# Turning a prompt's keys for their store by 32x32 block transposes on VectorE, stored in runs of 128 bytes

### Which function is being tuned?

```python
h = rms_norm(x, g_norm)
z = einsum('bsd,de->bse', h, w_in)            # 512 prompt and 8 sample tokens, 7168 columns
qd, kd, vd, gd, qw, kw, vw, gw, qm, gm = split(z)
od = diff_attn(qd, kd, vd)                    # 4 heads, two key halves of 128 each, values of 256
ow = dilated_attn(qw, kw, vw)                 # 4 heads of 128
om = memory_attn(qm, mk, mv)                  # 256 memory tokens, 4 heads of 128
cat = concat(rms_norm(od) * silu(gd), ow * silu(gw), om * silu(gm))
y = rms_norm(x + cat @ w_out, g_final)
return (y, ...,
        kd as k_diff_prompt,                  # (1, 1, 512, 4, 2, 128)
        kw as k_win_prompt,                   # (1, 1, 512, 4, 128)
        ...)
```

### What does the change do?

For the twelve `kd` and `kw` tiles the job "nat" is gone from the plan, and with it TensorE's four transposes, the use of `t_ps` and ScalarE's copy. A job "flip" stands in their place, one slot after the tile is done: VectorE transposes each 32x32 block of `kT` in its place, from SBUF to SBUF, into `k_nat`. In `k_nat` partition 32q + i then holds, for token 32t + i, the features 32q to 32q + 31. SyncE stores that in four transfers, one for each q, whose DRAM side is in runs of 32 floats, 128 bytes. VectorE, not ScalarE, now waits for the store of the tile before. The memory keys and the values are turned as before.

```diff
+SQUARED = ('kd', 'kw')
+SQ_SIDE = 32
@@ plan()
-        if kind in ("mk", "mv", "kd", "kw", "vd", "vw"):
+        if kind in SQUARED:
+            put(s + 1, "flip", n, 0.65)
+        elif kind[0] == "m" and n < FIRST_IN or kind in ("kd", "kw", "vd", "vw"):
             put(s + (6, 3)[n] if n < 2 else s + (2 if n < FIRST_IN else 1), "nat", n)
...
+KEYS = [n for n, t in enumerate(TILES) if t[0] in ("kd", "kw")]
+
+def keys_stored(i):
+    first = len(NAT_K) - len(KEYS)
+    return 16 * min(i, first) + 16 * (P // SQ_SIDE) * max(i - first, 0)
...
+        out_blocks = {
+            "kd": k_diff_prompt.rearrange("a b (t i) h c (q j) -> q i (a b t) (h c) j", i=SQ_SIDE, j=SQ_SIDE),
+            "kw": k_win_prompt.rearrange("a b (t i) h (q j) -> q i (a b t) h j", i=SQ_SIDE, j=SQ_SIDE),
+        }
@@ SyncE
+                    if kind == "flip" and TILES[what][0][0] == "k":
+                        tile_kind, h, c = TILES[what]
+                        j = 2 * h + c if tile_kind == "kd" else h
+                        sp.wait_ge(s_kflip, KEYS.index(what) + 1)
+                        for q in range(P // SQ_SIDE):
+                            src = k_nat[q * SQ_SIDE:(q + 1) * SQ_SIDE, 0:SEQ].rearrange("p (t d) -> p t d", d=SQ_SIDE)
+                            sp.dma_start(out_blocks[tile_kind][q, :, :, j, :], src).then_inc(s_kout, 16)
@@ VectorE
+            def flip(n):
+                kind, h, c = TILES[n]
+                wait_tile(dve, n)
+                if kind[0] == "k":
+                    dve.wait_ge(s_kout, keys_stored(NAT_K.index(n)))
+                    nc.vector.transpose(k_nat[:, 0:SEQ], kT_t[:, key_slot(kind, h, c), 0:SEQ]).then_inc(s_kflip, 1)
```

More of the change, by code:

```diff
@@ L671, in hybrid_decoder @@
         s_osq, s_orstd = sem("o_squares"), sem("o_rstd")
+        s_kflip = sem("k_blocks_turned")
         s_kout, s_vout = sem("k_stored"), [sem("v_stored0"), sem("v_stored1")]
@@ L1000, in _ @@
             sp.wait_ge(s_yout, 16 * (2 * NBLK + 1))
-            sp.wait_ge(s_kout, 16 * len(NAT_K))
+            sp.wait_ge(s_kout, keys_stored(len(NAT_K)))
             sp.wait_ge(s_mvout, 16 * H)
@@ L1416, in part_copy @@
                 if k == 0:
-                    act.wait_ge(s_kout, 16 * len(NAT_K))
+                    act.wait_ge(s_kout, keys_stored(len(NAT_K)))
                 else:
@@ L2098, in slot @@
                         evac(what)
+                    elif kind == "flip":
+                        flip(what)
                     elif kind == "mem":
```

### What does the profiler show before the change?

One profiled execution on the slowest core, in us unless ns is written; L12 is line 12 of the kernel. 1 busy time (PEld: TensorE's weight loads), 2 busy tenths in 40 slices (PEclk: granted clock), 3 DMA queues, 4 the chain that ended last, 5 costly groups with the idle time before them and its releaser, 6 DMA issues.

```text
span 1024.2 us, 24053 instructions
## 1 busy us (share of the span) xinstructions
PE 1001.9 (98%) x8103; PEld 982.1 (96%) x8103; DVE 724.6 (71%) x2687; ACT 441.4 (43%) x1169; POOL 55.6 (5%) x122
## 2 busy tenths in 40 slices
PE   7899999999999999999999999999999999999995
PEld 7899999999999999999999999999999999999995
DVE  5683267677788877778777667577774786588874
ACT  5673222322333333443343544325565365545552
POOL 0100000000000000000000001000000100000002
PEclk9999999999999999999999999999999999999998
DMA  8864289988878877776866686899661524234424
GB/s 271 276 183 120 65 248 268 291 260 249 253 219 265 253 234 230 229 218 206 247 198 182 190 256 191 227 284 279 193 196 55 157 77 150 94 103 145 124 84 167
DMA packets 254522, 203.33 MB, mean 199 GB/s; under 512 B 12481, under 2 KB 207671, under 8 KB 253751
## 3 DMA queue, kind: packets, MB, share of 16 engines
q1 hardware_dynamic: 253934, 200.67, 65.7%
q10 hardware_dynamic: 464, 1.12, 0.3%
HBM read 189.98 MB, written 11.76 MB: 197 GB/s over the span
## 4 chain that ended last, share of the span: by engine, by line
PE 91%; DMA 2%; DVE 2%; ACT 2%; issue 2%; POOL 0%; DVEq 0%; SPq 0%; POOLq 0%; ACTq 0%
PE z L1101 71%; PE z L1127 8%; PE o_ps L1197 2%; PE s_ps L1160 2%; PE t_ps L1147 2%; DMA w_raw<-in_w_mem_kv_dram 2%; PE t_ps L1187 1%; PE s_ps L1165 1%; PE o_ps L1202 1%; DVE w_lo L1685 1%; PE s_ps L1033 1%; PE o_ps L1206 1%; PE o_ps L1246 1%; ACT w_hi L1355 1%; DMA pages<-in_cache_mem_k_dram 1%
## 5 line engine op out<-in xcount | busy, mean ns | idle before, releaser
L1101 PE MATMUL z<-act_hi,w_hi 128*128 128x260 f32 (+1 forms) x2048 | 442.1, 292 | 1.1 <-DVE w_lo L1685 1.1
L1101 PE MATMUL z<-act_hi,w_lo 128*128 128x260 f32 (+1 forms) x2048 | 423.1, 283 | 0.0
L1101 PE MATMUL z<-act_lo,w_hi 128*128 128x260 f32 (+1 forms) x2048 | 422.2, 283 | 0.0
L1101 PEld LDWEIGHTS z<-act_hi,w_hi 128*128 128x128 f32 x2048 | 322.2, 189 | 7.3 <-issue 2.8
L1101 PEld LDWEIGHTS z<-act_lo,w_hi 128*128 128x128 f32 x2048 | 320.7, 189 | 0.0
L1101 PEld LDWEIGHTS z<-act_hi,w_lo 128*128 128x128 f32 x2048 | 320.3, 189 | 0.0
L1685 DVE TENSOR_TENSOR w_lo<-w_raw,w_hi 128x512 fp32r<-128x512 f32 x302 | 207.2, 688 | 134.7 <-ACT w_hi L1355 133.7
L1355 ACT ACTIVATE w_hi<-w_raw 128x512 fp32r<-128x512 f32 x302 | 186.3, 626 | 201.6 <-PE z L1101 173.6
L1874 DVE CUSTOM_DVE_ANT_0 pages<-pages,q_bc 128x128 f32<-128x128 f32 x640 | 144.5, 288 | 23.0 <-DMA pages<-in_cache_k_win_dram 14.1
L1903 DVE SCALAR_TENSOR_TENSOR v_acc<-pages,dec_a,v_acc 128x256 f32<-128x256 f32 x224 | 94.5, 479 | 1.9 <-DMA pages<-in_cache_v_diff_dram 1.8
L1482 ACT ACTIVATE probs<-probs,st_n 128x128 f32<-128x128 f32 (+3 forms) x48 | 26.8, 558 | 80.1 <-DVE st_n L1813 79.6
(11 more groups left out here) (236 smaller groups left out, 1123.3 us busy)
## 6 DMA issues: line engine op xcount, KB each, us to landing
w_raw<-in_w_in_dram SPq DMA_DIRECT2D x224, 256.0 KB, 4.5
pages<-in_cache_k_diff_dram SPq DMA_DIRECT2D x128, 256.0 KB, 4.9
pages<-in_cache_v_diff_dram SPq DMA_DIRECT2D x128, 256.0 KB, 3.8
w_raw<-in_w_out_dram SPq DMA_DIRECT2D x64, 256.0 KB, 2.9
w_raw<-in_w_mem_kv_dram SPq DMA_DIRECT2D x32, 256.0 KB, 6.1
cat<-in_x_prompt_dram SPq DMA_DIRECT2D x8, 1024.0 KB, 7.9
q_bc<-q_rows_dram SPq DMA_DIRECT2D x32, 256.0 KB, 6.6
pages<-in_cache_mem_k_dram SPq DMA_DIRECT2D x16, 256.0 KB, 6.5
```

Source lines behind the costliest of these rows:

```text
L1101: last = nc.tensor.matmul(zb[:, bank, 0:b - a], lhs[:, w], rhs[:, kt, a:b], start=(kt == 0 and m == 0), stop=(kt == KT - 1 and m == 2))
```

### What were the times without the change?

| what | value |
|---|---|
| time, median of 3 | 1023.28 us (1022.29 to 1024.01) |
| profiled execution, span | 1024.2 us |
| TensorE busy | 1001.9 us (98%), granted clock full in nearly all of the span |
| VectorE busy | 724.6 us (71%) |
| ScalarE busy | 441.4 us (43%) |
| DMA | 254522 packets, 203.33 MB, mean 199 GB/s; the queue that carries nearly all: 65.7% of 16 engines |
| chain that ended last | PE 91%, DMA 2%, DVE 2%, ACT 2%, issue 2% |

### What was expected?

The prediction took TensorE to bound the kernel where the change acts. From 1023.3 us it took 5.3 us of turns and added back 1 us for window-key waits, giving 1019.0 us, range 1016 to 1030.

### Faster or slower?

The edit cost 0.78% of the run time.

The changed kernel took 1030.87 us (median of 6 runs, 1026.40 to 1034.02), the kernel before beside it 1022.58 us. The ratio is 1.0078 (95% interval 1.006 to 1.0096): slower by 0.8%. The profiled execution took 1031.67 us, span 1029.9.

A forecast was written before the change was run, and what follows sets the result against it.

The forecast's parts named there:

- TensorE's turns go, 5.3 us off the path: Key turn on TensorE: removing 48 transposes, 0.44 us for each of twelve tiles, takes 5.3 us off the path.
- VectorE's transposes cost 0.7 us each and nothing on the path: Key turn on VectorE: twelve added transposes at 0.7 us each, 8 us, off the path at 62 to 73% busy.
- Short packets cost the page's mean of 42 ns, 48 us of all engines in all: Key stores: 2048 packets of 128 bytes at 42 ns take 5.4 us of all engines per tile, not 1.3; 48 in all.
- the landing of the stores: Key stores on the DMA engines: landing, 4.9 us at the median, should grow to 8 to 10 us.
- The store becomes four issues, 1.3 us more on SyncE: SyncE's queue: four store issues instead of one, at 0.43 us each, about 1.3 us more.
- worst case: Key stores: packets at twice the mean, late weights, TensorE starved some 12 us, 1030 us; slower by over 0.2% had chance 0.28.
- The window keys are the weak place, through VectorE waiting for the store: Window key tiles: VectorE takes over ScalarE's store waits of 2.4 to 5.1 us; 1 us of the gain lost.
- The other side: Key stores: 11 us of engines per tile, VectorE stands 6 us or more, 1030 us; slower by over 0.2% had chance 0.28.

### Why was the prediction wrong?

The main cause: the store of a key tile as 2048 packets of 128 bytes holds SyncE's queue. From the store's begin to the end of the next issue it takes 2.5 to 6.9 us, 56 us over the twelve tiles, where it took 1.0 to 2.3 us and 14 us. The weights and cache pages, which SyncE issues behind the store in program order, come late, and TensorE, which stood 0.9 us between 180 and 720 us, stands 11.1 us. With the transposes kept on VectorE and the store put back to runs of 512 bytes the kernel took 1021.97 us, against 1030.87 us for the change: in this kernel the store's form costs 9 us, and the rest of the change, without it, is a gain of 1.4 us. With the keys still turned on TensorE the same short runs cost 4.9 us (1028.27 us against 1023.40), so about 4 of the 9 us come only where the two parts of the change meet. What makes them is open.

**TensorE's turns go, 5.3 us off the path.** They went: TensorE's share of the work fell by 48 matmuls. But the step from "off the path" to "off the time" was too large. With the long store the gain was 1.4 us. In the traced execution of that kernel, the slowest of ten, TensorE reached a turn of the memory attention early and waited 2.96 us there where it had waited 0.68, because VectorE was waiting for a page of memory keys. Around the stand TensorE was granted the lower clock for a while, about 1.4 us more, and at 620 to 720 us it stood another 2.5 us where it had stood 0.2. The chain of waits said what bound each stretch with TensorE as late as it was, not with TensorE 3.5 us earlier.

**VectorE's transposes cost 0.7 us each and nothing on the path.** They took 703 ns. That they did not make the kernel slower than before, with long stores, is shown by the kernel of 1021.97 us, which has them all. How much of the gain they ate, and how much the 68 jobs did that the plan moved by a slot to make room for them, was not tried. The Trainium skill (VectorE: DVE Perf Modes, "The three transpose paths") says that VectorE turns only 32x32 blocks, each by itself. The kernel is written so: the runs of its store are one row of such a block, 32 floats. No run here tries a larger block.

**Short packets cost the page's mean of 42 ns, 48 us of all engines in all.** Too much by five times. The queue's packets took 10 us more of all engines (65.7% of 1024.2 us against 66.3% of 1029.9 us). The mean of 42 ns was of packets mostly of 512 bytes and up; in the trace of the change the 24576 packets of 128 bytes took 12.8 ns on the mean, those of 512 bytes 29 ns. The DMA engines were not what filled up: their share from 180 to 720 us is 0.80 before and after. Nor did the landing of the stores grow to 8 to 10 us: its median is 4.2 us for each of the four transfers (4.9 us before for the one), and 6.7 us where one transfer carries all 2048 runs. The Trainium skill (DMA: Bandwidth & Descriptors, "Specifications") gives 512 bytes as the least transfer for full rate and says that below it the engine reads, modifies and writes. That short runs are dear for the engines agrees with the trace, 12.8 ns for a quarter of the bytes that take 29 ns; of extra reads the profile's counter shows nothing, 189.98 MB before and after.

**The store becomes four issues, 1.3 us more on SyncE.** This is the step that failed, and with it the sum, which has no term for late weights and pages. An issue was priced by its own duration in a queue of long packets. Four issues of long runs did cost that little: with them the kernel took 1021.59 us. Four issues of short runs took 4.1 us at the first key tile and 5.9 us at the second window tile, not the 1.7 us of four times 0.43. One issue of 2048 short runs was itself over in 0.55 us, but the issue behind it took 5.27 us, and that kernel took 1032.37 us. The prediction put late weights only into its worst case, by way of busy DMA engines.

**The window keys are the weak place, through VectorE waiting for the store.** Right place, wrong wait. With long runs for the four window tiles alone the kernel took 1023.47 us, so these four carry 7.4 of the 9.3 us between all tiles long (1021.59 us, four issues) and none long. But VectorE waited only 8.6 us for stores, less than ScalarE had (11.8 us). What came late was SyncE's next issues: waits for raw weights on ScalarE rose from 15.8 to 59.2 us between 180 and 720 us. Such a sum is not a price: it was 28.3 us in the kernel of 1021.97 us and 44.0 us in that of 1023.47 us. It costs where it reaches TensorE, and that is at the window tiles. There SyncE has the pages of the window cache to issue too, and TensorE, which stood 0.2 us between 620 and 720 us before, stood 6.8 us, of it 1.85 us for `w_lo`, the half of the split weights that VectorE makes, and 2.27 us for a value tile.

**Is the hold all of it?** Seven tiny transfers behind a store of long runs, with 1344 packets of 64 bytes in place of 24576 of 128 bytes, held SyncE about as long as in the change: 60 us over the twelve tiles against 56, and 20.2 against 21.6 us at the four window tiles. The kernel took 1028.36 us. In ratios that is 0.0072 of the change's 0.0097, three quarters. The intervals (each about 0.002 wide on either side) do not say whether the last quarter is there; if it is, it may come from the hold at the window tiles or from the short packets in the engines. That the loss grows steeply with the hold is shown: held 7.4 to 7.9 us, the kernel took 1051.68 us.

**The other side.** The rival in the prediction gave 1030 us, from packets of twice the mean: full engines, VectorE standing 6 us or more at three window keys, weights late, TensorE starved for 12 us. The weights did come late, and TensorE stood 11.1 us. But the engines' time rose by 10 us and not by more than a hundred, and VectorE's longest stand for a store was 3.5 us. That the time was met is luck.

### What carries over to other kernels?

Count what a transfer does to the queue that issues it: the price of a store in many short runs is paid by whatever stands behind it in the same program order, and it shows in the duration of the next issue, not of its own. Slack does not run out evenly: a hold of 2.4 us for a tile cost nothing here, 5.3 us cost 6 us of time and 7.4 us cost 30. The waits of the engines beside the binding one are a sign and not a price; count where the binding engine stands. And a gain taken from the binding engine is worth only as much as the engine next in line has room for at each meeting point.

### What did the runs show of the hardware?

- SyncE's issue of 256 KB of weights behind a key store in runs of 512 bytes took 0.51 us at most tiles. Behind one store of 2048 runs of 128 bytes, itself issued in 0.55 to 0.68 us, the same issue took 4.49 us at the first key tile, 5.27 us at the second window tile, and 1.1 to 5.6 us over all twelve. The landing time of the weights, from their issue, did not change (4.5 and 4.4 us).
- A packet of 128 bytes took 12.8 ns of its DMA engine on the mean of 24576, one of 512 bytes 29 ns (trace of the change).
- VectorE turned the 32x32 blocks of 128x512 floats, SBUF to SBUF, in 703 ns (median of twelve).
- Four transfers of a key tile from GpSimd stood about 3.9 us apart for no wait that the profile shows, in a kernel of 1091.75 us; moving them there was no way out.
- After some stands of TensorE its mean granted clock fell below full speed, toward the lower level of 1.2 GHz, and after others it did not. In the change, TensorE stood 1.85 us at 669.66 us, and the windows (busy us, clock, DMA share, GB/s) around it read:

```profile
665.00:670.00 5.00, 3.15 (x26) 1.00 1.05 283
670.00:675.00 5.00, 5.00 (x31) 0.66 0.69 156
675.00:680.00 5.00, 5.00 (x43) 1.00 0.63 193
```

A clock of 0.66 for 5 us is 1.7 us lost, nearly as much again as the stand itself. After the longer stand of 2.27 us at 682.37 us it was 1.00, and so it was after a stand of 3.2 us in the kernel with one store of short runs.
